# Hybrid decoder block: the final norm written to four tiles of its own, its stores issued after the next x tiles have landed

## The chip, the cores and the metric

The kernel runs on all eight cores of one Trainium2 chip. The batch is split: each core works on 2 of the 16 sequences, with the same weights, and the cores exchange nothing. The time of a run is that of the slowest core, in microseconds of device time, and a kernel's time is the median over its runs.

## The reference, cut to what matters

x is (16, 2048, 1024) in float32. Sixteen learned meta tokens stand ahead of each sequence and are dropped at the end. One layer:

```python
u = rms_norm(h, norm_mix_g) @ w_in                      # 1024 -> 2576
y_conv = conv_group(c_val, c_gate, ...)                 # GLU, causal depthwise conv (31 taps), LayerNorm, swish
y_gla = gla_group(q, k, v, g, gate_lr, ...)             # 4 heads, chunked gated linear attention
h = h + concat([y_conv, y_gla]) @ w_out                 # 1024 -> 1024
h = h + (silu(rms_norm(h) @ w_gate) * (rms_norm(h) @ w_up)) @ w_down   # 1024 -> 2816 -> 1024
y = rms_norm(h, norm_final_g)                           # the final norm; y is what is stored
```

## The kernel before

A core's 4096 tokens are cut into eight blocks of T = 512 tokens. A block passes through two stages: the mixer (norm, input projection, convolution, linear attention, output projection) and the FFN (22 steps of gate and up projection, `gu`, then the down projection, then `final`, the final norm). Tokens lie in tiles of 128 rows (`NT` = 4 tiles per block), and the residual stream of a block lies in four float32 tiles of 128 x 1024, `h[hs][t]`. There are two sets of these, `hs` = 0 and 1, used in turn by even and odd blocks. Weights do not fit in the on-chip memory: from the second pass on, each 512 KB weight tile is fetched anew for each block over the SP queue (`wring<-wsc`, line 469) into a ring. The FFN has four slots of the ring. Two consecutive `gu` steps share a pair of tiles, one gate and one up tile, and the pair after next is fetched when a pair has been used up.

While the FFN of block b runs, the mixer of block b+1 is mixed into it: `merge` puts the mixer's units between 15% and 93% of the FFN's work. The mixer of block b+2 is mixed into the FFN of block b+1 in the same way; its x tiles go into the set `h` that block b has just left.

What lies at the seam between FFN(b) and FFN(b+1), for b = 0 to 5 (six seams):

- `final` (line 1391 on) squares the four tiles on ACT (line 1394), works out the four inverse roots on DVE (`rsq_row`, lines 609 to 616), multiplies each tile in place on DVE (line 1400, `h<-h,stf,gfin`) and stores it over POOL's queue (line 1403, `out<-h`).
- The first unit of the mixer of block b+2 fetches its four x tiles over POOL's queue into the same `h` tiles (line 687, `h<-xin`). As the tile is still the source of the store, each fetch waits until the store of its tile has landed.
- Then, for each tile: `norm` (square on ACT, line 627; the root on DVE, lines 595 to 602; multiply on DVE, line 639), eight transposes on TensorE (`transp`, line 652), and a copy to `xT` on ACT (line 655). All further mixer work needs `xT`.
- Meanwhile TensorE does the `gu` steps of FFN(b+1), two groups of eight matmuls of 512 columns each (line 661, `ps<-x2T,wring`).

The order of the instructions on each engine is fixed when the program is built. `Prog.schedule` runs a list schedule: an operation becomes ready when the operations it depends on have ended by the planner's own costs, and of the ready ones the one with the lowest rank (its place in the merged plan) goes next. Engines then take their instructions strictly in that order. For a DMA the planner reckons its issue, a transfer at 320 GB/s behind the queue's other transfers (1.64 us for 512 KB), 5 us more on POOL's queue, and the argument `extra`:

```python
dma_free[e] = max(dma_free[e], free[e]) + o.nbytes / DMA_RATE
end = dma_free[e] + (5.0 if e == "pool" else 3.0) + o.extra
```

Four buffers that belong to the mixer matter for the change: `spb` and `csb` (128 x 2 x 512 float32, the decay of the linear attention, written by `gate_z`, line 785, and `decay`, line 870) and the two halves of `yT` (128 x 8 x 512 bf16, the input of the output projection, written at lines 1063 and 1231).

Of the kernel before, what the change touches and what calls it, by code (L numbers as in the profile page):

```python
# [7 lines left out]
F32 = mybir.dt.float32  # L8
# [3 lines left out]
ALU = mybir.AluOpType  # L12
# [9 lines left out]
NT = 4  # L22
# [234 lines left out]
def build_program(nseq, seqlen):  # L257
# [21 lines left out]
    out = nc.dram_tensor("out", [ntok, D], F32, kind="ExternalOutput").ap()  # L279
# [3 lines left out]
    with es:  # L283
# [7 lines left out]
        yT = sb("yT", [128, KC, T], BF16)  # L291
# [71 lines left out]
        def build(wseq):  # L363
# [41 lines left out]
            x2f = x2T[:].rearrange("p k n -> p (k n)")  # L405
            stage = [(x2f[:, t * D:(t + 1) * D], Buf(f"stage{t}")) for t in range(NT)]
            Bpre = Buf("pre")
            Bfin = []
            Bwsc = [Buf(f"wsc{i}") for i in range(N_WT)]
            Bps = [Buf(f"ps{i}", psum=True) for i in range(8)]  # L410
# [255 lines left out]
            def mixer(hs, row0, first, meta, load, front=False):  # L666
# [16 lines left out]
                @unit(0.1)  # L683
                def _():
                    if load:
                        for t in range(NT):
                            P.add("sp" if front else "pool", lambda e, t=t: e.dma_start(
                                out=h[hs][t][:], in_=xin[row0 + t * 128:row0 + (t + 1) * 128, :]),
                                W=[Bh[hs][t]], dkey=f"x1_{t}" if front else f"h{hs}_{t}", after=[P.all[pace[0]]] if front else (),
                                rank=0.0 if front else None, extra=10.0 if front else 0.0)  # L690
                    if first and not meta:
                        P.add("pool", lambda e: e.tensor_copy(out=U[:, 1], in_=S0[:]), R=[BS0], W=[BU[1]])
                        P.add("dve", lambda e: e.memset(clast[:], 1.0), W=[Bcl])
                        P.add("pool", lambda e: e.tensor_copy(out=vT[:, :, 0:32], in_=hist0[:]), R=[Bhist0], W=Bhist)
                    for t in range(NT if front else 1):
                        xni[t] = norm(h[hs][t], Bh[hs][t], gmix, t, stage[t] if front else None, scrap=scrap(t))
# [591 lines left out]
            def ffn(hs, orow0, last):  # L1288
# [102 lines left out]
                def final():  # L1391
                    for t in range(NT):
                        i = nxt("xn", 2)
                        P.add("act", lambda e, t=t, i=i: e.activation(out=xn_tm[i][:], in_=h[hs][t][:], func=AF.Square,
                                                                      accum_out=stf[:, 0, t:t + 1]),
                              R=[Bh[hs][t]], W=[Bxn[i], Bstf])
                    y = rsq_row([stf[:, k, :] for k in range(6)], Bstf, 1.0 / D, RMS_EPS)
                    for t in range(NT):
                        ht, Bht = h[hs][t], Bh[hs][t]
                        P.add("dve", lambda e, t=t, ht=ht: e.scalar_tensor_tensor(out=ht[:], in0=ht[:], scalar=y[:, t:t + 1], in1=gfin[:],  # L1400
                                                                                  op0=ALU.mult, op1=ALU.mult),
                              R=[Bht, Bstf, Bgain[id(gfin)]], W=[Bht])
                        P.add("pool", lambda e, t=t, ht=ht: e.dma_start(out=out[orow0 + t * 128:orow0 + (t + 1) * 128, :], in_=ht[:]),  # L1403
                              R=[Bht], dkey=f"h{hs}_{t}")
                units.append((0.0, final))
                return units

            blocks = [(s_i * seqlen + b * T, b == 0) for s_i in range(nseq) for b in range(nblk_seq)]
            nb = len(blocks)
            pace, lnread = [], []  # L1410
            m0 = mixer(0, blocks[0][0], True, True, False)
            m1 = mixer(1, blocks[1][0], blocks[1][1], False, True, front=True)
            f1 = [fn for _, fn in m1]
# [20 lines left out]
                mode[0] = md  # L1434
                fn()
            P.rank = 1e9
            P.add("sp", None, W=Bh[0] + Bh[1] + Bwsc + Bfin)
            return P, order

        _, wseq = build(None)  # L1440
# [86 lines left out]
```

How the kernel before makes its waits and increments, by code:

```python
    def emit(self, eng_name, eng, esem, dsem):  # L212
        seen = {}
        for b in self.ops[eng_name]:
            waits = {}
            for a in b.deps:
                if not self._needs_wait(a, b):
                    continue
                if a.dma:
                    s, v = dsem[a.dkey], (self.dcount[a.dkey] if a.dkey.startswith("const") else a.dval)
                else:
                    s, v = esem[a.eng], a.ticket
                k = id(s)
                if k not in waits or waits[k][1] < v:
                    waits[k] = (s, v)
            for k, (s, v) in waits.items():
                if seen.get(k, 0) >= v:
                    continue
                seen[k] = v
                eng.wait_ge(s, v)
            if b.fn is None:
                continue
            ins = b.fn(eng)
            if b.dma:
                ins.then_inc(dsem[b.dkey], 16)
            elif b.sig:
                ins.then_inc(esem[eng_name], 1)
```

## Time and profile before

| | us |
|---|---|
| runs (three) | 1533.12, 1537.0, 1546.17; median 1537.0 |
| the profiled execution | 1545.81 |
| its span on the slowest core (core 1) | 1544.3 |
| spans of all cores | 1513.1 to 1544.3 |
| TensorE matmul busy on core 1 | 1475.4 (96%) |
| VectorE, ScalarE, GpSimd busy | 900.2 (58%), 565.3 (37%), 231.8 (15%) |

The span runs from the first to the last instruction of a core; 1.5 us lie around it. A time in a row counts from the start of the span. In a timeline a row merges like instructions of one engine, and "[1.75 <-DVE stn L600]" says that the engine stood still for 1.75 us before it, until the named instruction let it go. SP and POOL only issue transfers; how long one takes to land is given separately.

### The profile page before, as it was taken

The page shows a single profiled execution, that of the slowest core. Times are in us where ns is not written, and L with a number is a line of the kernel's source. Part 1 is how long each engine was busy: PE and PEld are TensorE (multiplying, and loading weights), DVE is VectorE, ACT ScalarE, POOL GpSimd, SP SyncE. Part 2 cuts the span into 40 slices and gives each one's busy share as a digit, 9 for nine tenths or more (in the row PEclk, how much of TensorE's full clock was granted, in tenths as well). Part 3 has the DMA queues.
Part 4 walks back from the last instruction along what each step waited for, and adds up shares of the span by engine and source line. Part 5 has one row for each costly group of instructions (what it writes and reads, how often), then busy time and mean ns, then how long its engine had stood idle before and what let it go on. Part 6 is the DMA issues. An engine that isn't in the chain of part 4 may idle for free.

```text
span 1544.3 us, 26362 instructions; the slowest of 8 cores (1513.1 to 1544.3 us)
## 1 busy us (share of the span) xinstructions
PE 1475.4 (96%) x8258; PEld 688.7 (45%) x8258; DVE 900.2 (58%) x1821; ACT 565.3 (37%) x880; POOL 231.8 (15%) x327
## 2 busy tenths in 40 slices
PE   4978999989999999999999989999999999999998
PEld 2433444434444444444444444444444444444443
DVE  6654455257655685555855567654766567655532
ACT  4465422134523344233442335322352234523113
POOL 2241421110420104000030002201031010300000
PEclk9989999999999999999999999999999999999999
DMA  9999589988676853357633765447554474444652
GB/s 184 258 214 223 153 170 199 199 270 215 173 193 190 246 180 124 123 191 218 180 110 123 227 196 160 131 152 241 160 160 137 151 245 145 147 149 150 207 158 99
DMA packets 79943, 276.08 MB, mean 179 GB/s; under 512 B 10928, under 2 KB 11312, under 8 KB 79808
## 3 DMA queue, kind: packets, MB, share of 16 engines
q1 hardware_dynamic: 55440, 188.79, 39.6%
q0 software_dynamic: 23184, 83.96, 22.9%
q10 hardware_dynamic: 1184, 1.65, 0.4%
q8 instruction: 70, 1.15, 0.3%
q14 instruction: 65, 0.53, 0.1%
HBM read 249.45 MB, written 41.94 MB: 189 GB/s over the span
## 4 chain that ended last, share of the span: by engine, by line
PE 82%; DMA 9%; issue 3%; SPq 2%; DVE 2%; ACT 2%; DVEq 0%; POOL 0%; ACTq 0%; POOLq 0%
PE ps L661 55%; PE ps L1326 17%; DMA wring<-wsc 4%; PE ps L923 3%; DMA h<-xin 2%; SPq L826 2%; PE ps L652 2%; PE ps L1358 1%; DMA h<-wpack 1%; DMA out<-h 1%; PE ps L782 1%; PE ps L1228 0%; DMA rep<-vT 0%; PE ps L948 0%; PE ps L951 0%
## 5 line engine op out<-in xcount | busy, mean ns | idle before, releaser
L661 PE MATMUL ps<-x2T,wring 128*128 128x512 bf16 x2752 | 619.4, 381 | 9.6 <-DMA wring<-wsc 8.6
L661 PEld LDWEIGHTS ps<-x2T,wring 128*128 128x128 bf16 x2752 | 265.4, 98 | 336.9 <-issue 33.2
L1326 PE MATMUL ps<-wring,actT 128*128 128x512 bf16 x1320 | 297.1, 379 | 3.1 <-DVE actT L1307 2.0
L1304 ACT ACTIVATE ftmp<-ps 128x512 f32<-128x512 f32 x176 | 104.2, 595 | 289.7 <-PE ps L661 260.9
L1305 DVE SCALAR_TENSOR_TENSOR ftmp<-ftmp,ps 128x512 f32<-128x512 f32 x176 | 119.9, 684 | 153.6 <-ACT ftmp L1304 152.0
L1326 PEld LDWEIGHTS ps<-wring,actT 128*128 128x128 bf16 x1320 | 127.7, 98 | 151.4 <-issue 4.0
L661 PE MATMUL ps<-xT,wring 128*128 128x512 bf16 x736 | 165.6, 382 | 1.9 <-ACT xT L655 1.3
L1307 DVE SCALAR_TENSOR_TENSOR actT<-ftmp,ps 128x512 bf16<-128x512 f32 x176 | 119.9, 684 | 43.3 <-PE ps L661 39.3
L759 DVE SCALAR_TENSOR_TENSOR rep<-vT,wtap,rep 128x512 f32<-128x512 bf16 x180 | 134.4, 747 | 9.7 <-DVE acf L882 0.4
L661 PE MATMUL ps<-wring,yT 128*128 128x512 bf16 x512 | 116.5, 379 | 0.0
L661 PEld LDWEIGHTS ps<-xT,wring 128*128 128x128 bf16 x736 | 72.0, 98 | 89.9 <-issue 6.5
L661 PE MATMUL ps<-wring,xT 128*128 128x512 bf16 x448 | 107.2, 386 | 3.8 <-DMA wring<-wsc 3.8
L627 ACT ACTIVATE xn_tm<-h 128x1024 bf16<-128x1024 f32 x60 | 63.2, 1054 | 75.3 <-DMA h<-xin 40.3
L1271 DVE TENSOR_TENSOR h<-h,ps 128x512 f32<-128x512 f32 x64 | 43.8, 685 | 62.9 <-PE ps L661 62.0
L1335 DVE TENSOR_TENSOR h<-h,ps 128x512 f32<-128x512 f32 x60 | 38.4, 680 | 67.8 <-PE ps L1326 67.8
L655 ACT ACTIVATE x2T<-ps 128x1024 bf16<-128x1024 bf16 x32 | 32.6, 1023 | 121.8 <-PE ps L652 121.8
L1403 POOL DMA_DIRECT2D out<-h x28 | 15.3, 545 | 404.7 <-DVE h L1400 399.4
L661 PEld LDWEIGHTS ps<-wring,yT 128*128 128x128 bf16 x512 | 49.3, 98 | 58.2 <-issue 0.8
L661 PEld LDWEIGHTS ps<-wring,xT 128*128 128x128 bf16 x448 | 43.6, 99 | 57.9 <-issue 10.9
L652 PE MATMUL ps<-ident,xn_tm 128*128 128x128 bf16 x488 | 38.5, 225 | 31.6 <-DVE xn_tm L639 18.5
L1139 POOL TENSOR_TENSOR Rbd<-U,acf 64x256 bf16<-64x256 f32 x64 | 45.1, 704 | 131.2 <-PE ps L661 51.3
L923 PE MATMUL ps<-rep,wcv 128*32 128x512 bf16 x832 | 51.2, 396 | 4.7 <-DMA rep<-vT 4.7
(211 smaller groups left out, 1351.5 us busy)
## 6 DMA issues: line engine op xcount, KB each, us to landing
wring<-wsc SPq DMA_DIRECT2D x320, 512.0 KB, 4.5
wring<-wpack POOLq DMA_DIRECT2D x50, 512.0 KB, 8.5
wsc<-wring POOLq DMA_DIRECT2D x38, 512.0 KB, 7.8
out<-h POOLq DMA_DIRECT2D x28, 512.0 KB, 7.1
h<-xin POOLq DMA_DIRECT2D x24, 512.0 KB, 11.6
rep<-vT SPq DMA_DIRECT2D x96, 102.0 KB, 2.2
h<-xin SPq DMA_DIRECT2D x8, 512.0 KB, 12.0
actT<-wpack POOLq DMA_DIRECT2D x6, 512.0 KB, 24.2
```

Of the source, the lines that this page charges most:

```text
L627: P.add("act", lambda e: e.activation(out=xn, in_=ht[:], func=AF.Square, accum_out=stt[:, 0:1]), R=[Bht], W=[Bx, Bs_])
L652: ins = e.transpose(out=ptb[:, kc, :], in_=xn[:, kc * 128:(kc + 1) * 128], identity=ident[:])
L661: ins = e.matmul(pt_ap, lhsT=lhs(kc), rhs=rhs(kc), start=(kc == 0), stop=(kc == KC - 1))
L759: P.add("dve", lambda e: e.scalar_tensor_tensor(out=y, in0=src, scalar=wtap[:, c, k:k + 1], in1=y, op0=ALU.mult, op1=ALU.add), R=[BvT[c], ...
L923: ins = e.matmul(pcv[g * 32:(g + 1) * 32, :], lhsT=wcv[:, c, g, a, :], rhs=rep[:, g, c, 4 * a:4 * a + T], start=(a == 0), stop=(a == 7))
L1139: P.add("pool", lambda e, t=t, hh=hh, rows=rows, c_=c_: e.tensor_tensor(out=Rbd[rows, t, :, hh, :], in0=U[rows, c_, :, :], in1=acf[rows, : ...
L1271: P.add("dve", lambda e, hh_=hh_, pt=pt: e.tensor_tensor(out=hh_, in0=hh_, in1=pt[:], op=ALU.add), R=[Bpt, Bh[hs][t]], W=[Bh[hs][t]])
L1304: P.add("act", lambda e: e.activation(out=th[:], in_=pg[:], func=AF.Tanh, scale=0.5), R=[Bpg], W=[Bth])
L1305: P.add("dve", lambda e: e.scalar_tensor_tensor(out=th[:], in0=th[:], scalar=1.0, in1=pg[:], op0=ALU.add, op1=ALU.mult), R=[Bpg, Bth], W=[ ...
L1307: P.add("dve", lambda e: e.scalar_tensor_tensor(out=actT[:, j, :], in0=th[:], scalar=0.5, in1=pu[:], op0=ALU.mult, op1=ALU.mult), R=[Bpu, ...
L1326: ins = e.matmul(ps[t][:], lhsT=actT[:, j, t * 128:(t + 1) * 128], rhs=wd3[:, j - 4 * s_, :], start=(j == 0), stop=(j == NJ - 1))
L1335: P.add("dve", lambda e, t=t, hh_=hh_: e.tensor_tensor(out=hh_, in0=hh_, in1=ps[t][:], op=ALU.add), R=[Bps[t], Bh[hs][t]], W=[Bh[hs][t]])
```

## The change

Four tiles of 128 x 1024 float32 are made out of buffers that the mixer does not use at the seam: `spb`, `csb` and the two halves of `yT`, seen as float32. `final` multiplies into these and no longer in place. The store of tile t reads its new home. The x tiles of block b+2 are fetched into `h` with no store to wait for, and the store of tile t is placed behind the fetches in POOL's queue with a wait on x tile t. In the planner the fetch gets 4 us of `extra`. For the last block that goes through `final` (the seventh; no x tiles follow) the stores are issued at once. The eighth block ends in `tail`, which is unchanged.

```diff
+            flat = [yT[:, 4 * i:4 * i + 4, :].rearrange("p a n -> p (a n)").bitcast(F32) for i in range(2)]
+            ohome = [(spb[:].rearrange("p a n -> p (a n)"), Bsp), (csb[:].rearrange("p a n -> p (a n)"), [Bcs]),
+                     (flat[0], ByTc), (flat[1], ByTg)]
...
-                                rank=0.0 if front else None, extra=10.0 if front else 0.0)
+                                rank=0.0 if front else None, extra=10.0 if front else 4.0)
+                        if stores:
+                            landed, store = P.all[-NT:], stores.pop()
+                            for t in range(NT):
+                                store(t, [landed[t]])
...
-                        P.add("dve", lambda e, t=t, ht=ht: e.scalar_tensor_tensor(out=ht[:], in0=ht[:], scalar=y[:, t:t + 1], in1=gfin[:],
-                                                                                  op0=ALU.mult, op1=ALU.mult),
-                              R=[Bht, Bstf, Bgain[id(gfin)]], W=[Bht])
-                        P.add("pool", lambda e, t=t, ht=ht: e.dma_start(out=out[orow0 + t * 128:orow0 + (t + 1) * 128, :], in_=ht[:]),
-                              R=[Bht], dkey=f"h{hs}_{t}")
+                        P.add("dve", lambda e, t=t, ht=ht: e.scalar_tensor_tensor(out=ohome[t][0], in0=ht[:], scalar=y[:, t:t + 1],
+                                                                                  in1=gfin[:], op0=ALU.mult, op1=ALU.mult),
+                              R=[Bht, Bstf, Bgain[id(gfin)]], W=ohome[t][1])
+
+                    def store(t, after):
+                        P.add("pool", lambda e: e.dma_start(out=out[orow0 + t * 128:orow0 + (t + 1) * 128, :], in_=ohome[t][0]),
+                              R=ohome[t][1], dkey=f"out{t}", after=after)
+                    if orow0 == blocks[-2][0]:
+                        for t in range(NT):
+                            store(t, [])
+                    else:
+                        stores.append(store)
...
-            P.add("sp", None, W=Bh[0] + Bh[1] + Bwsc + Bfin)
+            P.add("sp", None, W=Bh[0] + Bh[1] + Bwsc + Bfin + Bsp + [Bcs] + ByTc + ByTg)
```

## Rows read from the trace of the kernel before

**Rows 1.** Spans and mean granted clock of the cores.

```profile
core 0: 1541.7 us, clock 0.991
core 1: 1544.3 us, clock 0.990
...
core 6: 1538.6 us, clock 0.993
core 7: 1540.2 us, clock 0.991
```

**Rows 2.** TensorE's waits, core 1, 320 to 1290 us: total us, times, longest.

```profile
PE ps L652 <- DVE stn L600: 13.1, 6, 3.1
PE ps L661 <- DMA wring<-wsc: 5.1, 7, 1.4
```

**Rows 3.** The same on core 6.

```profile
PE ps L661 <- DMA wring<-wsc: 11.0, 13, 2.0
PE ps L652 <- DVE stn L600: 7.9, 6, 2.1
```

**Rows 4.** The same on core 7.

```profile
PE ps L652 <- DVE stn L600: 9.9, 6, 3.4
PE ps L661 <- DMA wring<-wsc: 5.5, 7, 1.5
```

**Rows 5.** The same on core 0.

```profile
PE ps L652 <- DVE stn L600: 11.7, 5, 3.3
PE ps L661 <- DMA wring<-wsc: 8.1, 6, 2.9
```

**Rows 6.** Timeline of POOL, core 1, second seam: start us, us, instruction.

```profile
506.46 0.53 POOL L1403 DMA_DIRECT2D out<-h  x1 [29.03 <-DVE h L1400]
...
511.84 0.53 POOL L687 DMA_DIRECT2D h<-xin  x1 [1.27 <-DMA out<-h]
...
520.40 0.53 POOL L687 DMA_DIRECT2D h<-xin  x1 [1.76 <-DMA out<-h]
```

**Rows 7.** Timeline of all engines, core 1, second seam.

```profile
525.47 1.89 PE L661 MATMUL ps<-x2T,wring 128*128 128x512 bf16 x8 [0.55 <-DMA wring<-wsc]
...
525.97 1.06 ACT L627 ACTIVATE xn_tm<-h 128x1024 bf16<-128x1024 f32 x1 [3.20 <-DMA h<-xin]
...
529.10 0.61 PE L652 MATMUL ps<-ident,xn_tm 128*128 128x128 bf16 x8 [1.75 <-DVE stn L600]
...
529.55 3.62 PE L661 MATMUL ps<-x2T,wring 128*128 128x512 bf16 x16
```

**Rows 8.** The 20 fetches of x (L687) on core 1, 340 to 1300 us.

```profile
DMA to landing us min/median/max: 9.6/11.7/13.4
```

**Rows 9.** The 20 stores (L1403) on core 1, 340 to 1300 us.

```profile
DMA to landing us min/median/max: 3.0/7.6/10.4
```

**Rows 10.** Core 1, weight tile (L469) issued at 517.3 us.

```profile
DMA to landing us min/median/max: 11.1/11.1/11.1
```

**Rows 11.** Core 1, the two weight tiles issued at 523.3 and 525.0 us.

```profile
DMA to landing us min/median/max: 8.0/8.2/8.4
```

**Rows 12.** Busy us by stretch: PE, PEld, DVE, ACT, POOL, clock, DMA share, GB/s.

```profile
507.00:512.00 5.00, 5.00 (x24) 2.15 (x23) 4.76 (x6) 0.60 (x1) 1.75 (x4) 1.00 0.89 259
512.00:520.00 8.00, 7.33 (x35) 3.16 (x33) 2.99 (x5) 1.79 (x3) 1.43 (x3) 1.00 1.01 312
```

**Rows 13.** Timeline of TensorE, core 1, third seam.

```profile
713.10 0.61 PE L652 MATMUL ps<-ident,xn_tm 128*128 128x128 bf16 x8 [2.19 <-DVE stn L600]
713.55 5.30 PE L661 MATMUL ps<-x2T,wring 128*128 128x512 bf16 x16
```

**Rows 14.** Busy us by stretch, the same seam; columns as in rows 12.

```profile
713.00:720.00 7.00, 6.90 (x37) 3.31 (x38) 5.23 (x15) 3.06 (x5) 0.00 (x0) 0.76 0.45 133
```

**Rows 15.** Instructions that use spb, core 1, 480 to 680 us: first and last start.

```profile
L785 ACT ACTIVATE spb<-ps,gb x2: 687/687/687, 560.3 to 561.1; 128x512 f32<-128x512 f32 x2
```

**Rows 16.** Instructions that use yT, core 1, 480 to 680 us: first and last start.

```profile
L661 PE MATMUL ps<-wring,yT x77: 376/379/379, 479.8 to 666.4; 128*128 128x512 bf16 x77
```

More of the change, by code:

```diff
@@ L1409, in build @@
             nb = len(blocks)
-            pace, lnread = [], []
+            pace, lnread, stores = [], [], []
             m0 = mixer(0, blocks[0][0], True, True, False)
```

## The prediction

> **What bounds the kernel now.** I read the spans of the cores first. The slowest is core 1 with 1544.3 us, and cores 0, 6 and 7 are within 6 us of it [rows 1]; whatever the change gives, it has to give to all four. I then asked what TensorE waits for, since its matmuls fill 96% of core 1's span. Past the first pass over the weights nearly all its waits lie at the six seams between one block's FFN and the next, and there are two kinds. One is at the transposes of the new x tiles: six waits, 13.1 us on core 1. The other is for weight tiles: 5.1 us on core 1 [rows 2]. The other slow cores show the same pair in other proportions: 7.9 and 11.0 us on core 6, 9.9 and 5.5 on core 7, 11.7 and 8.1 on core 0 [rows 3 to 5].
>
> The timelines of the second seam show the chain behind the first kind. I count from the first store, T = 506.46. The fetch of the first x tile follows at 511.84, 5.4 us later, once that store has landed; the fourth follows at 520.40 [rows 6]. A fetch then needs 9.6 to 13.4 us [rows 8], because it stands in the same queue behind the stores of the other tiles. The square of the second tile starts at 525.97, let go by its fetch, that is T + 19.5, and the transposes start at 529.10 after 1.75 us without work [rows 7]. From the second tile's landing to the transposes of the first it is 3.1 us. The second tile counts, because DVE's instructions for the roots of both are interleaved.
>
> **The change part by part.** *The multiplies.* Four per seam before and after, same shape, other output. Cost nothing, if the homes are free. yT is last read at 666.4, by the output projection [rows 16], and the third seam, whose transposes come at 713.10 [rows 13], has its T near 713.1 - 22.6 = 690.5, so 24 us lie between. If that cover were gone, DVE would wait there and the whole chain with it.
>
> *The stores, moved.* Four DMAs per seam as before, now behind four fetches in POOL's queue. Nothing of POOL's is due behind them before the mixer is well under way, so their waits hold up nobody. The next writer of a home is ACT with spb at 560.3 [rows 15], T + 53.8. Eight transfers a seam go through this queue in any order; before, the last fetch was issued at T + 13.9, so it landed at T + 27.3 at the latest [rows 6, 8]. The last store should land about then, 26 us ahead of that writer. Cost nothing; without that slack ACT and the decay would be late.
>
> *The fetches, earlier.* The second fetch is issued at T + 1.2, one multiply after the first. The trace has no fetch at the head of this queue, so its duration is bounded: below by the quickest store, 3.0 us [rows 9], above by the slowest fetch, 13.4 us [rows 8]. I take the stores' median, 7.6 us [rows 9], because the stores stood at the place in the queue where the fetches now stand. The tile lands at T + 8.8 (T + 4.2 to T + 14.6), and with the 3.1 us the transposes could start at T + 11.9, at the latest T + 17.7, or 524.2 in the second seam.
>
> *TensorE's order.* The planner reckoned a fetch's end at T + 14.2 (two times 0.41 + 1.64 + 5, and 0.12 between), now at T + 11.1 (once that, and 4). It will put the transposes some 3.1 us sooner, about one gu step of 16 matmuls (3.45 us of TensorE). TensorE stood ready for them at 529.10 - 1.75 = 527.35; it will now be at about 523.9. Against 524.2 the wait left is 0.3 us at worst, and none at the value I take. So the x wait goes.
>
> *What is late next: the weights.* The second seam's eight matmuls behind the first transposes start at 529.55 [rows 7]; their weight tile, issued at 517.3, took 11.1 us and landed at 528.4 [rows 10]. Had x been there, they could have started at 528.4, not much sooner. By then a second set of transposes (0.45 us of TensorE) will be done as well. So the change earns 1.15 + 0.45 = 1.6 us of that 1.75 at most, and 1.25 if a landing needs 0.35 us to let TensorE go. I take 1.4, which is 80%, and apply it to every x wait.
>
> *The sum.* Core 1: 13.1 x 0.8 = 10.5. It gets a little more: after the third seam's wait the granted clock was 0.76 over 7 us [rows 14], between TensorE's levels of 1.2 and 2.4 GHz, and 16 matmuls took 5.30 us [rows 13] instead of 3.62 [rows 7], which is 1.7. Core 1 comes to 1544.3 - 10.5 - 1.7 = 1532.1. Core 0: 1541.7 - 9.4 = 1532.3. Core 7: 1540.2 - 7.9 = 1532.3. Core 6: 1538.6 - 6.3 = 1532.3. So the span is 1532.3, and with the 1.5 us around it 1533.8 against the profiled 1545.8, a factor of 0.992. The profiled execution is slow for the runs shown, whose median is 1537.0; the factor on it gives 1525.
>
> **The rivals.** *The weights come sooner too.* Early in the seam only fetches and weights would be under way. While stores and weights moved, the DMA engines carried 259 GB/s; in the stretch in which the first fetches came in it was 312 [rows 12]. Two weight tiles issued when only fetches were left took 8.0 and 8.4 us [rows 11], the one with both kinds around it 11.1 [rows 10]. The transposes that come sooner also stretch TensorE's need for weights. Against it: the bytes of a seam stay the same, and so does the queue they compete with. If both waits went wholly, core 1 would end at 1544.3 - 13.1 - 5.1 = 1526.1, the others sooner, and the time would be 1527.6 / 1545.8 x 1537.0 = 1519.
>
> The Trainium skill (DMA: Bandwidth & Descriptors, Specifications) gives some 358 GB/s as the memory's limit for one core; the 312 of rows 12 lie below it, and by this figure there is room for the second case, 1519. The same page (Queues, rings and completion order) says that each DMA engine takes the queues that have work in turn, packet by packet; by that the weights get their turns whichever transfers POOL's queue holds, and the time is the 1525 of the sum.
>
> *The fetches are no quicker.* If the second fetch landed later than T + 16.1, or 14.9 us after its issue, TensorE would wait for x as long as now, since the planner has moved the transposes forward. That is more than any of the 20 fetches took [rows 8]. The time would be 1537.
>
> *Slower: the fetches starve the weights.* Four fetches at once, at the seam's start, could hold back the weight tiles of the first gu steps. Each us of added weight wait per seam costs 6 us. From 2 us per seam the gain is gone; from 4.6 the kernel is over 1% slower; at 5 the span is 1532.3 + 30 and the time 1555. Against it speak the 8.0 and 8.4 us [rows 11] beside fetches alone, which is no worse than beside stores.
>
> **How the numbers follow.** Forecast (x wait gone, weight waits stay) 0.53, its own range 1520 to 1531; weights sooner too 0.26; fetches no quicker 0.14; weights starved 0.07. The likeliest gives 1525. A measurement of this kernel can tell about 1% from no change, that is 1521.6 and 1552.4. Faster than that are most of the second case (0.22) and the quick end of the first (0.09): 0.31. Slower is the last case where it goes beyond 4.6 us: 0.06. The rest is 0.63. The range for 8 in 10 reaches over the second case to 1514 and over the third to 1541.
>
> **What the profile would show.** Right: POOL's fetches follow each other at the multiplies' pace with no wait for `out<-h`; the first ones land within 9 us; TensorE's wait at the transposes falls from 13.1 us to under 3 on core 1, with no stretch at 0.76 behind it; its wait for weight tiles stays between 5 and 11 us on the slow cores; the last store lands 20 us or more ahead of the write of spb. Wrong: fetches that take over 12 us, weight waits that grow by what the x waits lose, a DVE multiply that waits for a reader of its home, or ACT waiting at line 785 for a store.

## The result, and the profile after

The changed kernel is faster by half a per cent: the ratio of its time to that of the kernel before is 0.9949, with an interval of 0.9928 to 0.9970. Its median is 1532.6 us over 20 runs (1544.6 for the kernel before over 20). Runs in which a whole die is slowed are left out of every ratio here; without them the middles are 1532.3 and 1540.8. Two later measurements gave 0.9943 and 0.9961. So the time lies in the range of the prediction (1514 to 1541), all three intervals lie below 1, and the gain is smaller than the 0.8% forecast.

The profiled execution took 1532.84 us. The spans of some of its cores, to be held against [rows 1]:

```profile
core 0: 1513.8 us, clock 0.995
core 1: 1531.0 us, clock 0.992
...
core 6: 1526.2 us, clock 0.993
core 7: 1510.4 us, clock 0.994
```

Cores 0 and 7, slow before, are now fast. In each pair of neighbours (0 and 1, 2 and 3, 4 and 5, 6 and 7) one core needs 1509 to 1514 us and the other 1526 to 1531.

This holds beyond the one profile. I call a pair late when both its cores need over 1528 us, as 0 and 1, and 6 and 7, did in the profile before. The spans of every core are on record for 96 runs of the kernel before that count in the ratios of the experiments: 97 of their 384 pairs are late. The 65 runs with a late pair have a median of 1543.7 us, the 31 without one 1533.4. Of the changed kernel 35 such runs are on record, with one late pair among 140, and the 34 without one have a median of 1532.8. So nearly all of the gain is that late pairs no longer occur. In the other pairs the slower core needs 1526.4 us before and 1527.5 after (medians). Why a pair becomes late, and which part of the change ends it, no run isolates.

TensorE's waits from 320 to 1290 us (total us, times, longest), on core 1 and then on core 6, answer [rows 2, 3]. Line 661 has become 664, line 652 is 655:

```profile
PE ps L664 <- DMA wring<-wsc: 7.9, 6, 2.7
PE ps L664 <- DVE stn L600: 3.4, 2, 2.2
```

```profile
PE ps L664 <- DMA wring<-wsc: 5.6, 5, 1.8
PE ps L664 <- DVE stn L600: 2.1, 2, 1.3
PE ps L664 <- DVE stn L598: 2.0, 2, 1.1
```

The wait at the transposes (13.1 and 7.9 us before) is gone on every core. What is left are the waits of the `gu` matmuls for weights: 11.3 us on core 1, 9.7 on core 6. The rows that name DVE belong to that sum: at 703.14, for instance, the weight tile had landed at 702.9, long after the root that is named. By the same reading the 5.1 us of [rows 2] lack a row of 0.8 and become 5.9; core 6 had 11.0.

Cores 1 and 6 stood in late pairs before and do not now, so they are not like for like. Core 5 before is: the slower core of a pair that is not late, with 1528.3 us.

```profile
PE ps L652 <- DVE stn L600: 3.9, 4, 1.2
PE ps L661 <- DMA wring<-wsc: 3.5, 4, 1.0
```

That is 3.9 us for x and 3.5 for weights. The slower cores after (1, 3, 4 and 6) wait 6.3 to 11.3 us for weights. So outside late pairs the weights took back about what the x wait gave.

What this is worth on the slowest core is seen in the stretches of the span (columns as in [rows 12]: ahead of the first bracket stand the length of the stretch and TensorE's busy time in it). Core 1 before, then core 1 after:

```profile
0.00:300.00 300.00, 261.75 (x1632) 125.64 (x1633) 156.96 (x342) 123.54 (x196) 78.22 (x127) 0.97 0.89 199
300.00:400.00 100.00, 93.58 (x512) 42.17 (x514) 65.98 (x118) 38.12 (x59) 12.86 (x24) 1.00 0.84 235
400.00:1290.00 890.00, 872.84 (x4831) 407.46 (x4824) 545.55 (x1117) 326.24 (x497) 119.84 (x152) 0.99 0.57 173
1290.00:1544.30 254.30, 247.22 (x1295) 113.48 (x1293) 131.72 (x245) 77.44 (x130) 20.91 (x24) 1.00 0.48 152
```

```profile
0.00:300.00 300.00, 262.47 (x1641) 126.37 (x1642) 157.04 (x342) 125.08 (x197) 78.29 (x127) 0.98 0.90 200
300.00:400.00 100.00, 93.29 (x507) 41.76 (x509) 65.61 (x118) 36.34 (x57) 12.97 (x24) 0.98 0.85 234
400.00:1290.00 890.00, 881.20 (x4886) 411.70 (x4878) 556.34 (x1135) 330.27 (x505) 119.61 (x152) 1.00 0.55 175
1290.00:1531.00 241.00, 234.53 (x1235) 108.07 (x1233) 118.69 (x227) 72.21 (x123) 20.57 (x24) 0.99 0.46 154
```

I call "lost" what a stretch is longer than TensorE's busy time in it; cores whose trace lacks some 150 matmuls (here 2 and 4) are left out of losses throughout. In the five later seams, 400 to 1290 us, core 1 lost 17.2 us before and 8.8 after. The first pass over the weights lost 38.2 and 37.5, the first seam 6.4 and 6.7, the end 7.1 and 6.5. TensorE's busy time itself went from 1475.4 to 1471.5 us, with a mean granted clock of 0.992 where it was 0.990. Together that is the 13.3 us between the two spans. Core 5 before lost 5.4 us in the five later seams, no more than the slower cores after (8.8, 5.3 and 8.0 on cores 1, 3 and 6).

The second seam shows where the new wait sits. POOL's queue, core 1 (start us, us, instruction, idle time before it and what ended it; compare [rows 6]):

```profile
506.04 0.53 POOL L690 DMA_DIRECT2D h<-xin  x1 [30.75 <-DVE spb L1407]
507.23 0.54 POOL L690 DMA_DIRECT2D h<-xin  x1 [0.66 <-issue]
...
512.40 0.54 POOL L1412 DMA_DIRECT2D out<-spb  x1 [2.27 <-DMA h<-xin]
...
521.40 0.53 POOL L1412 DMA_DIRECT2D out<-yT  x1 [2.20 <-DMA h<-xin]
```

T, in the changed kernel, is the issue of the first fetch, which now comes first: 506.04 here. Four fetches go out in 3.6 us, and the first store joins them while three are still under way. TensorE in the same seam, from the timeline of all engines (compare [rows 7]):

```profile
520.31 3.61 PE L664 MATMUL ps<-x2T,wring 128*128 128x512 bf16 x16 [1.57 <-DMA wring<-wsc]
...
523.76 0.61 PE L655 MATMUL ps<-ident,xn_tm 128*128 128x128 bf16 x8
```

The transposes find x ready. The wait has moved ahead of them, to a tile that I call B: the second tile of the third weight pair, issued 3.7 us after T. D is the second tile of the fourth pair. The row of that one DMA (before, then after) in this seam:

```profile
DMA to landing us min/median/max: 9.1/9.1/9.1
```

```profile
DMA to landing us min/median/max: 10.3/10.3/10.3
```

Over the five seams it took 8.0 to 9.9 us before (mean 8.9) and 9.6 to 10.6 after (mean 10.2). With a landing of 10.3 us TensorE waited 1.57 us, so there is room for some 8.7 us.

### The profile page after: what moved, and what is told of

It reads as the page before. It is cut to its first block, busy times and chain, and to the rows that moved or that the text cites. A ratio compares the mean times of both kernels' runs of the same rounds, so it can differ in the third digit from the quotient of the medians.

```text
span 1531.0 us, 26415 instructions; the slowest of 8 cores (1509.2 to 1531.0 us)
## 1 busy us (share of the span) xinstructions
PE 1471.5 (96%) x8258; PEld 687.9 (45%) x8258; DVE 897.7 (59%) x1821; ACT 563.9 (37%) x880; POOL 231.4 (15%) x327
## 4 chain that ended last, share of the span: by engine, by line
PE 88%; DMA 6%; SPq 2%; issue 1%; ACT 1%; DVE 1%; DVEq 0%; POOL 0%; ACTq 0%; POOLq 0%
PE ps L664 61%; PE ps L1333 17%; DMA wring<-wsc 4%; PE ps L930 3%; PE ps L655 2%; SPq L833 1%; DMA h<-wpack 1%; PE ps L1365 1%; PE ps L789 1%; DMA wring<-wpack 1%; PE ps L1235 1%; DMA rep<-vT 0%; PE ps L955 0%; PE ps L958 0%; PE ps L1200 0%
## 5 line engine op out<-in xcount | busy, mean ns | idle before, releaser
L664 PEld LDWEIGHTS ps<-x2T,wring 128*128 128x128 bf16 x2752 | 264.9, 98 | 341.8 <-issue 38.3
L690 POOL DMA_DIRECT2D h<-xin x24 | 13.0, 542 | 334.5 <-DVE spb L1407 323.1
## 6 DMA issues: line engine op xcount, KB each, us to landing
out<-spb POOLq DMA_DIRECT2D x7, 512.0 KB, 11.3
```

Of the source, the lines that this page charges most:

```text
L664: ins = e.matmul(pt_ap, lhsT=lhs(kc), rhs=rhs(kc), start=(kc == 0), stop=(kc == KC - 1))
```

## The experiments

All are edits of the changed kernel, unless it is said otherwise, and all ratios are to the kernel before, run on the same chip. The first question was whether the change's new weight waits come from the four fetches sent at once, from the stores between them, or from neither.

**after_again, after_third.** The change itself.

> The changed kernel again, to compare with the others of this group. Both theories: 0.993 to 0.997 of the kernel before, no wait of TensorE at the transposes of x, weight waits of 7 to 12 us on the slower cores.

> The change once more, on the same chip as the two runs with late transposes at some seams, so that they can be set beside it: ratio 0.993 to 0.997 by the two earlier measurements.

Measured 0.9943 (0.9915 to 0.9971) and 0.9961 (0.9927 to 0.9996). The half per cent repeats.

**two_at_once.** At the five later seams fetch t waits for fetch t-2 and each store for the transfer two ahead of it, so that two transfers of POOL's queue are under way. The planner's `extra` is set so that every engine's order stays that of the change.

```diff
-                                W=[Bh[hs][t]], dkey=f"x1_{t}" if front else f"h{hs}_{t}", after=[P.all[pace[0]]] if front else (),
-                                rank=0.0 if front else None, extra=10.0 if front else 4.0)
+                                W=[Bh[hs][t]], dkey=f"x1_{t}" if front else f"h{hs}_{t}", after=[P.all[pace[0]]] if front else [P.all[-2]] if stores and t >= 2 and row0 != blocks[2][0] else (),
+                                rank=0.0 if front else None, extra=10.0 if front else -3.9 if stores and t >= 2 and row0 != blocks[2][0] else 4.0)
...
-                                store(t, [landed[t]])
+                                store(t, [landed[t]] if row0 == blocks[2][0] else [P.all[-2]])
```

> Only two of a seam's eight transfers in POOL's queue are under way at a time (a fetch waits for the fetch two ahead of it, a store likewise); every engine's order stays as in the changed kernel. Theory A (the four fetches at the seam's start hold back the up tile of the third weight pair, which lands 10.5 us after its issue where it took 9.0 before): that tile lands in 9 us or less, the weight waits on the slower cores halve, and the time falls by 3 to 7 us against the changed kernel (0.990 to 0.993 of the kernel before). Theory B (a seam's weights are late by the bytes of the seam, in whatever way they are spread): weight waits and time as in the changed kernel, within 2 us.

> The kernel with two transfers at a time at the five later seams once more, for a second measurement. If the waits at the seams are what the pacing removes (16.9 of 17.2 us of lost TensorE time between 345 and 1290 us on core 1), the ratio is 0.987 to 0.991; if its first ratio of 0.9886 was luck and it is no better than the change, 0.993 to 0.996.

Measured 0.9886 (0.9842 to 0.9931), and once more 0.9886 (0.9840 to 0.9932). Core 7, one of its slow cores, from 400 to 1290 us:

```profile
400.00:1290.00 890.00, 889.64 (x4927) 417.05 (x4920) 567.86 (x1153) 334.73 (x510) 119.58 (x153) 1.00 0.56 177
```

Of 890 us TensorE loses 0.4. POOL's queue on that core in the second seam, and the landing of tile B there:

```profile
505.20 0.53 POOL L690 DMA_DIRECT2D h<-xin  x1 [28.66 <-DVE spb L1407]
506.39 0.54 POOL L690 DMA_DIRECT2D h<-xin  x1 [0.66 <-issue]
510.02 0.53 POOL L690 DMA_DIRECT2D h<-xin  x1 [3.09 <-DVE actT L1314]
515.51 0.53 POOL L690 DMA_DIRECT2D h<-xin  x1 [4.96 <-ACT ftmp L1311]
518.15 0.54 POOL L1412 DMA_DIRECT2D out<-spb  x1 [2.11 <-DMA h<-xin]
...
530.40 0.53 POOL L1412 DMA_DIRECT2D out<-yT  x1 [4.28 <-DMA out<-csb]
```

```profile
DMA to landing us min/median/max: 8.2/8.2/8.2
```

The last store goes out at T + 25.2, 10 us later than in the change, and nobody waits for it. The instructions and their order on every engine are those of the change; only the number of POOL's transfers under way is another. That shows that the weight waits of the change come from what POOL's queue has under way.

**one_at_once.** Each transfer of the seam waits for the one ahead of it.

```diff
+                                W=[Bh[hs][t]], dkey=f"x1_{t}" if front else f"h{hs}_{t}", after=[P.all[pace[0]]] if front else [P.all[-1]] if stores and t >= 1 and row0 != blocks[2][0] else (),
+                                rank=0.0 if front else None, extra=10.0 if front else -5.55 if stores and t >= 1 and row0 != blocks[2][0] else 4.0)
...
+                                store(t, [landed[t]] if row0 == blocks[2][0] else [P.all[-1]])
```

> As the one before, but only one transfer of a seam under way at a time, fetches first; same order on every engine. Theory A: weight tiles land in 6 to 8 us, the weight waits nearly go, and the time falls by 5 to 10 us against the changed kernel, if the later x tiles still come in time; where they come late, waits at the transposes of tiles 2 to 4 appear. Theory B: time as in the changed kernel, or slower by the late x tiles.

Measured 0.9987 (0.9960 to 1.0014). TensorE's waits on core 0, 320 to 1290 us:

```profile
PE ps L655 <- DVE xn_tm L642: 10.6, 5, 3.1
PE ps L664 <- DMA wring<-wsc: 1.4, 1, 1.4
```

The weights come in time, but the fourth x tile is late: the gain turns back into a wait at the transposes. Late pairs are back too, 10 among the 40 of the runs that count.

**stores_first.** The homes of the change, but each store is issued at once, ahead of the fetches.

```diff
-                                rank=0.0 if front else None, extra=10.0 if front else 4.0)
+                                rank=0.0 if front else None, extra=10.0 if front else 2.35 - 1.64 * t)
...
-                    if orow0 == blocks[-2][0]:
+                    if True:
```

> The final norm in the four homes as in the changed kernel, but each store issued at once, ahead of the fetch of the same number; neither waits for the other. The transposes keep their place in TensorE's order. Theory A and B alike: the second fetch is the fourth transfer of the queue and lands some 9 to 11 us after its issue, against a slack of some 3 us at the transposes, so x waits of 1 us or less come back; time between the changed kernel and 3 us slower. If the wait of the stores for the landing is what the change lives on, 5 us slower or more.

Measured 0.9976 (0.9947 to 1.0004). The two largest of TensorE's waits on the slowest core, 7 (all its weight waits make 12.5 us), and tile B in its second seam:

```profile
PE ps L664 <- DMA wring<-wsc: 5.1, 5, 1.8
PE ps L664 <- DVE stn L605: 2.0, 1, 2.0
```

```profile
DMA to landing us min/median/max: 11.4/11.4/11.4
```

There is no wait for x at all, although the fetches stand behind the stores: the homes alone free x. The eight transfers at once cost tile B another half us on the mean (10.7). Placing the stores behind the fetches thus seems worth some 0.3%, or 5 us where at most 3 were expected, but the intervals (0.9943 for the change on this chip) overlap. Six late pairs among 44 occur here, with no wait for x, so late x is not all that makes them.

**fetches_paced, stores_paced.** The two halves of two_at_once; the diffs are against that kernel. The first puts the stores back as the change has them, the second the fetches. In the first the planner also puts the first store ahead of the fourth fetch in POOL's queue.

```diff
-                                store(t, [landed[t]] if row0 == blocks[2][0] else [P.all[-2]])
+                                store(t, [landed[t]])
```

```diff
-                                W=[Bh[hs][t]], dkey=f"x1_{t}" if front else f"h{hs}_{t}", after=[P.all[pace[0]]] if front else [P.all[-2]] if stores and t >= 2 and row0 != blocks[2][0] else (),
-                                rank=0.0 if front else None, extra=10.0 if front else -3.9 if stores and t >= 2 and row0 != blocks[2][0] else 4.0)
+                                W=[Bh[hs][t]], dkey=f"x1_{t}" if front else f"h{hs}_{t}", after=[P.all[pace[0]]] if front else (),
+                                rank=0.0 if front else None, extra=10.0 if front else 4.0)
```

> From the changed kernel only the fetches are held back: the third and fourth x tile are fetched when the first and second have landed; a store waits for its own x tile, as in the changed kernel. Theory A (the burst of four fetches at the seam's start holds back the third weight pair): most of what two transfers at a time gave comes back, 0.988 to 0.992 of the kernel before, and the up tile of the third pair lands within 7 us of its issue. Theory C (what counts is that stores and fetches are never under way together in numbers): the first stores now run beside the last fetches, four in all, so the gain is under half, 0.992 to 0.995.

> The other half alone: the four fetches are issued at once as in the changed kernel, and the stores go two at a time behind the third and fourth fetch. Theory A: the up tile of the third pair still lands 10 us after its issue, waits for weights and time as in the changed kernel, 0.993 to 0.996. Theory C: most of the gain of two at a time, 0.988 to 0.992.

Measured 0.9924 (0.9891 to 0.9958) and 0.9901 (0.9869 to 0.9933). From 400 to 1290 us, core 5 of the first and core 1 of the second:

```profile
400.00:1290.00 890.00, 887.21 (x4930) 414.98 (x4923) 562.88 (x1145) 335.14 (x509) 119.97 (x152) 1.00 0.56 176
```

```profile
400.00:1290.00 890.00, 889.46 (x4966) 416.61 (x4965) 564.99 (x1148) 335.02 (x510) 120.20 (x154) 1.00 0.56 177
```

Losses of 2.8 and 0.5 us. The theory that the four fetches at once do the harm falls: with all four out at once, and only the stores held back, tile B lands after 8.2 us on the mean and the waits of the five seams are gone. With only the fetches held back tile B is quicker still (7.0), but the stores now run beside the fourth pair, whose second tile D takes 9.9 us.

**small_fetches, small_stores.** Fetches, or stores, of 128 of the 1024 columns at the seams; the rest of x is not loaded, or the rest of the output not written. The planner's `extra` keeps its landing times of the change.

```diff
-                                out=h[hs][t][:], in_=xin[row0 + t * 128:row0 + (t + 1) * 128, :]),
+                                out=h[hs][t][:, 0:D if front else 128], in_=xin[row0 + t * 128:row0 + (t + 1) * 128, 0:D if front else 128]),
...
-                                rank=0.0 if front else None, extra=10.0 if front else 4.0)
+                                rank=0.0 if front else None, extra=10.0 if front else 5.435 + 0.41 * t)
```

```diff
-                        P.add("pool", lambda e: e.dma_start(out=out[orow0 + t * 128:orow0 + (t + 1) * 128, :], in_=ohome[t][0]),
+                        P.add("pool", lambda e: e.dma_start(out=out[orow0 + t * 128:orow0 + (t + 1) * 128, 0:128], in_=ohome[t][0][:, 0:128]),
```

> The fetches of x take only the first 128 of the 1024 columns of each tile, from the third block on, so the rest of a tile is what its last user left there and the result means nothing; the stores are whole. Every engine's order and the planner's landing times are those of the changed kernel. Theory A: the up tile of the third pair lands in 5 to 7 us, and with it the weight waits of the six seams go but for 2 us per core or less: spans of 1505 to 1520 us. Theory B (late by the bytes of the seam): half the bytes, so half the waits, spans up to 1522 on the slower cores. If the waits stay as they are, the stores hold the weights back.

> The change with stores of 128 of the 1024 columns, so that 7/8 of the stores' bytes at the seams are gone (the rest of the output stays unwritten); fetches are whole and all four are issued at once. Theory (stores mixed with fetches keep the weights waiting): the third pair's second tile lands in 8 to 9 us instead of 10.5, waits at the six seams under 2 us on every core, ratio 0.988 to 0.992, as with stores held back. Rival (four fetches at once are enough to starve the weights): tile 10 us and more, waits 6 us and more on the slow cores, ratio 0.994 to 0.996.

small_fetches: 0.9936 (0.9889 to 0.9983), a loss of 1.1 us in the five seams on its slowest core, 5, where tile B took 8.4 us on the mean (5 to 7 were expected). small_stores was run four times, too few for a ratio; its profiled execution took 1525.0 us and lost 0.5 to 5.9 us in the five seams, the most on core 6, where tile B still took 9.6 us (8.1 to 8.7 on the others). So small stores between the fetches cost that core something, which full stores kept out of the fetches' time (stores_paced) do not. Whether that is the number of transfers or of their packets was not tried.

**two_to_the_end, two_everywhere.** two_at_once, with the four stores after the last seam paced as well; and two_at_once with the first seam (300 to 345 us) paced as well.

```diff
-                            store(t, [])
+                            store(t, [P.all[-2]] if t >= 2 else [])
```

```diff
-                                W=[Bh[hs][t]], dkey=f"x1_{t}" if front else f"h{hs}_{t}", after=[P.all[pace[0]]] if front else [P.all[-2]] if stores and t >= 2 and row0 != blocks[2][0] else (),
-                                rank=0.0 if front else None, extra=10.0 if front else -3.9 if stores and t >= 2 and row0 != blocks[2][0] else 4.0)
-                                store(t, [landed[t]] if row0 == blocks[2][0] else [P.all[-2]])
+                                W=[Bh[hs][t]], dkey=f"x1_{t}" if front else f"h{hs}_{t}", after=[P.all[pace[0]]] if front else [P.all[-2]] if stores and t >= 2 else (),
+                                rank=0.0 if front else None, extra=10.0 if front else -3.9 if stores and t >= 2 else 4.0)
+                                store(t, [P.all[-2]])
```

> Two transfers at a time as before, and also at the last seam (four stores, no fetches), where the slower cores still wait some 0.4 to 1.1 us for a weight tile. Theory A: that wait goes, the time is that of two at a time or up to 1 us less. Theory B: no difference that can be measured.

> Two transfers of POOL's queue at a time at all seams, that at 311 to 345 us included, which the earlier run of this kind had left as in the change. Theory (the same pressure acts there): the waits of 2 to 3 us for weights at 311 to 345 us on slow cores fall under 1 us, ratio 0.985 to 0.989. Rival (that seam lies in the first pass over the weights, with fetches and stores of weights in the same queue, and pacing delays those or changes nothing): ratio 0.989 to 0.994, waits there as before or moved to a later weight tile.

Measured 0.9907 (0.9874 to 0.9941): no difference. And 0.9861 (0.9810 to 0.9912), the lowest of all and faster than both kernels, though not to be told from two_at_once. Its slowest core, 5:

```profile
300.00:400.00 100.00, 97.64 (x556) 44.66 (x557) 66.36 (x119) 38.98 (x60) 12.94 (x26) 1.00 0.87 245
400.00:1290.00 890.00, 889.67 (x4930) 417.09 (x4923) 567.99 (x1153) 335.58 (x511) 119.18 (x153) 1.00 0.57 177
```

The first seam loses 2.4 us, where cores 7 and 3 of two_at_once lost 4.5 and 5.2.

**planned_late, late_five, late_first, two_late, before_early.** The change also moved TensorE's transposes ahead by 16 matmuls, because the planner reckons with earlier fetches. planned_late puts them back at all seams, late_five at the five later ones, late_first at the first alone, where that also puts two stores between weight fetches in POOL's queue. two_late is two_at_once with the transposes put back. before_early is the kernel before with the transposes moved ahead.

Only the planner's `extra` of the fetches differs. In this order: planned_late, late_five, late_first, two_late (against two_at_once), before_early (against the kernel before).

```diff
-                                rank=0.0 if front else None, extra=10.0 if front else 4.0)
+                                rank=0.0 if front else None, extra=10.0 if front else 7.15)
+                                rank=0.0 if front else None, extra=10.0 if front else 4.0 if row0 == blocks[2][0] else 7.15)
+                                rank=0.0 if front else None, extra=10.0 if front else 7.15 if row0 == blocks[2][0] else 4.0)
...
-                                rank=0.0 if front else None, extra=10.0 if front else -3.9 if stores and t >= 2 and row0 != blocks[2][0] else 4.0)
+                                rank=0.0 if front else None, extra=10.0 if front else -3.9 if stores and t >= 2 and row0 != blocks[2][0] else 7.15)
...
-                                rank=0.0 if front else None, extra=10.0 if front else 0.0)
+                                rank=0.0 if front else None, extra=10.0 if front else -3.1)
```

> The change, but with 7.15 instead of 4 us of planner's extra on the fetches, so that the planner puts the first transposes of a seam after 136 matmuls, where the kernel before had them, instead of after 120; homes, fetches and stores are as in the change. Theory (the weights are late because of the transfers of the other queue, and the place of the transposes matters only as relief of the demand for weights): waits for weights at the third pair stay at 1 to 2 us per seam on the slow cores, those at the fourth pair come back because one more step of 16 matmuls is asked for before the transposes; in all 11 to 20 us of waits between 320 and 1290 us on a slow core, ratio to before 0.995 to 1.000. Rival (the earlier transposes are themselves what went wrong, or the place is without effect): waits for weights back at the 5 us of before on core 1, ratio 0.990 to 0.993 if the place did harm, 0.995 with the same waits as in the change if it has no effect.

> Two transfers of POOL's queue at a time at the five later seams, and the transposes after 136 matmuls instead of 120 (7.15 us of planner's extra on the first two fetches); every engine's order is that of the run with the late transposes. If what the pacing does is to bring the weights in time, and the earlier transposes in the change were worth their 8 us only because they put off the demand for late weights, then the waits between 345 and 1290 us stay under 3 us on every core here too, and the ratio is 0.986 to 0.991. If the earlier transposes are worth their time by themselves, some 8 us are lost against the run with early transposes and two transfers at a time: ratio 0.993 to 0.997.

> The kernel before, with minus 3.1 us of planner's extra on the fetches, so that the transposes come after 120 matmuls as in the change; homes and order of fetches and stores are those of before. Theory (the place of the transposes is worth something only when x is there): the wait for x grows by about 3.4 us at each seam on the slow cores, 13 to 33 us, waits for weights fall to nearly nothing, ratio 0.998 to 1.010. Rival (the planner's order alone is the whole gain of the change, x being early is of no use): ratio 0.993 to 0.997.

> The change, with the transposes after 136 matmuls (7.15 us of planner's extra) at the five later seams alone; the first seam and everything before it, and the whole of POOL's queue, are as in the change. If the place of the transposes at these seams is what earned the change its time, the ratio is 0.998 to 1.002 and a slow core loses 13 us or more of TensorE time between 400 and 1290 us. If the place is worth little there (the run with late transposes lost 9.0 and 10.5 us on its slow cores 6 and 3 in that stretch, the change 8.8 and 8.0 on cores 1 and 6), the ratio is 0.994 to 0.997 and the loss 8 to 11 us.

> The complement: transposes after 136 matmuls at the first seam alone, where it also puts the last two stores between weight fetches of the first pass in POOL's queue; the five later seams are as in the change. If the first seam made the run with late transposes slow, the ratio is 0.998 to 1.002 and a slow core loses 8 to 10 us between 300 and 400 us instead of 4 to 7. If the later seams did, the ratio stays at 0.994 to 0.996.

| | ratio | interval |
|---|---|---|
| planned_late | 1.0003 | 0.9975 to 1.0030 |
| late_five | 0.9967 | 0.9934 to 1.0000 |
| late_first | 0.9970 | 0.9942 to 0.9999 |
| two_late | 0.9913 | 0.9878 to 0.9948 |
| before_early | 1.0150 | 1.0073 to 1.0227 |

planned_late suggested that the whole gain hangs on the earlier transposes. The ratios of the two halves deny it: set beside after_third (0.9961, same chip) neither costs anything that they can tell. The spans tell a little more. The faster core of a pair needs 1511.3 us in after_third and 1511.5 in late_five, but 1514.8 in late_first and, on another chip, 1515.7 in planned_late (medians): the later seams cost nothing that shows, and the first seam, with the stores moved between weight fetches, some 3 us. Core 6 of planned_late, its slowest, from 400 to 1290 us:

```profile
400.00:1290.00 890.00, 881.04 (x4935) 411.31 (x4934) 554.97 (x1134) 331.70 (x505) 122.61 (x158) 1.00 0.55 176
```

It loses 9.0 us there, hardly more than the 8.8 of the change; the rest of its time lies in the first seam (9.0) and in the first 300 us (41.6), where TensorE's instructions are those of the change. Why the ratio of the whole is worse than those of its halves stays open. With the transposes late and the queue paced (two_late) the five seams lose 0.1 us on the slowest core: once weights come in time, the place is worth little. And in the kernel before the earlier place is a loss of 1.5%, more than the 1.0% expected at most: the place alone is not the gain. That x isn't there in time is the likely reason; no profile is shown for it.

Where the runs stand together, each with the mean landing of tiles B and D over the five later seams on one slow core and what TensorE lost there from 400 to 1290 us:

| | core | B, us | D, us | lost, us | ratio |
|---|---|---|---|---|---|
| before, late pair | 1 | 8.9 | 10.8 | 17.2 | 1 |
| before, other pair | 5 | 8.4 | 7.9 | 5.4 | 1 |
| the change | 1 | 10.2 | 9.1 | 8.8 | 0.9949 |
| stores_first | 7 | 10.7 | 9.2 | 10.8 | 0.9976 |
| planned_late | 6 | 10.3 | 9.2 | 9.0 | 1.0003 |
| fetches_paced | 5 | 7.0 | 9.9 | 2.8 | 0.9924 |
| stores_paced | 1 | 8.2 | 6.6 | 0.5 | 0.9901 |
| two_at_once | 7 | 7.7 | 7.7 | 0.4 | 0.9886 |

## Why the prediction was right and wrong

*The multiplies: right.* They take 1.28 us into the new homes, and DVE waits for no reader.

*The stores, moved: right.* The last of the second seam is issued at 521.40 and takes 7.4 us; `spb` is next written at 555.0, 26.2 us after that landing. The forecast was 26. The difference is right partly by luck: store and writer both came some 5 us sooner after T than reckoned.

*The fetches, earlier: right.* The second is issued 1.2 us after T and lands at T + 7.5; the forecast was T + 8.8. The rival "fetches no quicker" is out.

*TensorE's order: right.* The transposes stand after 120 matmuls, and the wait for x is gone on all cores.

*What is late next, the weights: wrong.* In the mechanism this is the step that failed. I took the weight waits to stay as they were, and gave 80% of every x wait to the gain. On core 1 they rose from 5.9 to 11.3 us, so that of the 13.1 us of x wait 7 to 8 remained as gain and not 10.5. On core 6 they went from 11.0 to 9.7, but both cores left a late pair; where the pair was not late, 3.9 us of x wait and 3.5 for weights became 6.3 to 11.3 for weights, and little or nothing was gained. I had looked at one tile of one seam, the D of 11.1 us [rows 10], and that tile did become quicker. Tile B ahead of it became slower, by 1.3 us on core 1 (and from 8.4 on core 5 before to 9.5 and more on cores 1, 3, 4 and 6 after), and it has less room. The evidence that I set against it, the 8.0 and 8.4 us beside fetches alone [rows 11], came from the end of a seam, where no store and at most three fetches were left; the change puts four fetches and the first stores beside tile B. Landing times from a quiet stretch were carried into a full one. So weights were starved as in the rival "fetches starve the weights", by about 1 us per seam on core 1, below the 2 us from which the gain there would have been eaten; but it takes the stores among the fetches to do it (stores_paced), not the four fetches that the rival names. Of the signs of being wrong, weight waits that grow by what the x waits lose came outside late pairs; the slower cores are at 6.3 to 11.3 us, where I had put 5 to 11.

From the Trainium skill (DMA: Bandwidth & Descriptors, Queues, rings and completion order), by which each DMA engine takes the queues in turn, I had concluded that the weights get their turns whatever POOL's queue holds. The runs don't bear that conclusion out: by what POOL's queue has under way, B's mean goes from 7.0 to 10.7 us.

*The sum: right by two errors.* For core 1 it gave 1532.1 us, and 1531.0 was measured. The waits gave some 3 us less than the forecast's 10.5; TensorE's busy time fell by 3.9 us, where the forecast had 1.7 for the clock. And "no stretch at 0.76" did not come: after one of the waits that are left the granted clock fell, though after the 1.57 us at 520.31 sixteen matmuls took the usual 3.61. TensorE at the third seam, and the stretch around it (granted clock third from the end):

```profile
703.14 4.43 PE L664 MATMUL ps<-x2T,wring 128*128 128x512 bf16 x13 [2.20 <-DVE stn L600]
```

```profile
703.00:708.00 5.00, 4.86 (x15) 1.92 (x16) 1.78 (x7) 0.00 (x0) 0.53 (x1) 0.66 1.01 411
```

*From the sum to the time: wrong,* and this made the number too low. The sum with what lies around the span was 1533.8 us; the median of 20 runs is 1532.6. I scaled it by 1537.0 / 1545.8, because the profiled execution was slower than the median of three runs, and came to 1525. Those three were no middle: over more runs it is 1540.8. The profiled execution of before lies 5 us above that, the one of after (1532.84) at its middle (1532.3). That is why two profiles differ by 13 us and the kernels by 8.5. The factor also took for granted that every run has waits like those of cores 0, 1, 6 and 7 to give. These four stood in two late pairs; 31 of 96 runs have none and took 1533.4 us already; runs of the change without one take 1532.8. No trace of the kernel before without a late pair exists, so that such runs have little x wait to lose is inferred from core 5.

*Within 1%: right* as the likeliest case; "weights sooner too" (1519) did not happen by the change, but is what two_everywhere reaches with 1522.2.

## What to carry to other kernels

When a wait on one transfer is taken away by sending it earlier, list what else is in flight at its new time, tile by tile, and how much room each has; the loss shows on the tile with the least room, not on the one that was late before. A burst that nobody needs at once (here the stores) is best held back by chaining each transfer to the one two ahead: that left order and instructions alone and doubled the gain. Ask of a profile whether its slowest cores stand for the runs: here the cores with the longest x waits belonged to a case that a third of the runs did not have. And scale a sum by the middle of many runs, or not at all.

## What the runs showed of the hardware

The landing of a 512 KB weight tile on SP's queue depends on what POOL's queue has under way: tile B took 7.7 us on the mean with two at a time, 8.2 beside four fetches with nothing behind them, 10.2 with stores issued among the fetches, and 10.7 with all eight at once. These are means on one slower core each. From B's issue to its landing in the second seam the DMA engines were busy for 0.98 and moved 315 GB/s in the change (core 1), and 0.91 and 295 with two at a time (core 7). The 5 us of the stretch above moved 411 GB/s, more than the 358 that the Trainium skill gives for a core, half of what a memory stack has (DMA: Bandwidth & Descriptors, Specifications).

In most profiles one core of each pair of neighbours is clearly slower than the other; in the profile before, two of the four pairs are late instead, both cores at 1538.6 to 1544.3 us. In the change the slow ones lose 37.5 to 38.3 us in the first 300 us (cores 1, 3, 6) and 5 to 9 in the five seams, the fast ones 32.7 to 35.1 and 1 to 2 (cores 0, 5, 7). With the seams paced the second part vanishes and the first stays: in two_at_once one core of a pair ends at 1505 to 1512 us and the other at 1517 to 1523. Which core it is changes from run to run. What the two share, what makes a pair late, and whether the first pass over the weights could be freed of it, was not tried.
